# Last stage of the second tile reordered, its last weights placed in a freed buffer, its scaling split over two engines, and the first tile's stores moved into the second tile

**Trace summary.** How to read it: one execution, slowest core, us unless ns; L and a number is a source line. 1 busy time by engine, 2 the same in 40 slices (tenths; PEclk the granted TensorE clock), 3 DMA queues, 4 the chain that set the end, 5 groups by cost and what they waited for, 6 DMA issues and landing times.

```text
span 2733.8 us, 34710 instructions; the slowest of 8 cores (2725.3 to 2733.8 us)
## 1 busy us (share of the span) xinstructions
PE 2669.3 (98%) x12845; PEld 1245.7 (46%) x12845; DVE 820.7 (30%) x1405; ACT 624.9 (23%) x1189; POOL 257.0 (9%) x413
## 2 busy tenths in 40 slices
PE   7999999999999999999999999999999999999997
PEld 3444554444444444444444445444444444444443
DVE  6330563132622122222450008604153112222224
ACT  3221443243111111010121125424311111011112
POOL 1000221100000000000000002210000000000000
PEclk8999999999999999999999999999999999999998
DMA  9745876435455554444996444443544444444474
GB/s 220 150 76 88 138 129 126 78 70 88 75 106 107 106 108 77 77 76 79 260 236 119 77 75 96 101 75 69 96 70 71 77 77 75 80 78 77 78 194 145
DMA packets 81875, 287.00 MB, mean 105 GB/s; under 512 B 9136, under 2 KB 9520, under 8 KB 80432
## 3 DMA queue, kind: packets, MB, share of 16 engines
q0 software_dynamic: 55440, 201.74, 44.8%
q1 hardware_dynamic: 26272, 83.05, 10.0%
HBM read 469.57 MB, written 16.91 MB: 178 GB/s over the span
## 4 chain that ended last, share of the span: by engine, by line
PE 92%; DMA 3%; DVE 2%; issue 1%; ACT 1%; POOL 0%; DVEq 0%; SPq 0%; ACTq 0%; POOLq 0%
PE ps L457 88%; DMA GN<-row 2%; PE ps L613 1%; PE ps L595 1%; DMA row<-IV 1%; DMA OT<-xs 1%; PE ps L633 0%; PE ps L643 0%; PE ps L603 0%; POOL GN L1253 0%; DVE OT L1223 0%; PE ps L666 0%; DVE IV L1069 0%; DVE hT L926 0%; ACT HX L898 0%
## 5 line engine op out<-in xcount | busy, mean ns | idle before, releaser
L457 PE MATMUL ps<-hT,RG 128*128 128x512 bf16 (+1 forms) x7296 | 1630.5, 379 | 3.5 <-ACT AR L852 1.9
L457 PEld LDWEIGHTS ps<-hT,RG 128*128 128x128 bf16 x7296 | 710.8, 98 | 828.3 <-issue 7.1
L457 PE MATMUL ps<-OT,RG 128*128 128x512 bf16 x2048 | 458.3, 379 | 0.0
L1235 POOL DMA_DIRECT2D RG<-wall x384 | 205.0, 537 | 2253.9 <-PE ps L457 2189.3
L1168 DVE TENSOR_TENSOR GN<-ps,GN 128x512 f32<-128x512 f32 x192 | 132.7, 691 | 833.7 <-PE ps L457 830.5
L881 ACT ACTIVATE GN<-ps 128x512 f32<-128x512 f32 x192 | 114.0, 596 | 896.2 <-PE ps L457 896.1
L457 PEld LDWEIGHTS ps<-OT,RG 128*128 128x128 bf16 x2048 | 200.2, 98 | 240.7
L457 PE MATMUL ps<-RG,AR 128*128 128x512 bf16 x1056 | 228.4, 379 | 0.7 <-DVE AR L1175 0.7
L457 PE MATMUL ps<-RG,hT 128*128 128x512 bf16 x1008 | 225.3, 381 | 0.0
L1039 DVE SCALAR_TENSOR_TENSOR AR<-OT 128x384 bf16<-128x384 f32 (+1 forms) x192 | 113.4, 618 | 271.2 <-ACT OT L820 270.2
L457 PEld LDWEIGHTS ps<-RG,AR 128*128 128x128 bf16 x1056 | 103.2, 98 | 125.6 <-issue 1.7
(11 more groups left out here) (145 smaller groups left out, 1115.8 us busy)
## 6 DMA issues: line engine op xcount, KB each, us to landing
RG<-wall POOLq DMA_DIRECT2D x384, 512.0 KB, 6.1
GN<-row SPq DMA_DIRECT2D x32, 512.0 KB, 5.1
OT<-xr SPq DMA_DIRECT2D x16, 1024.0 KB, 16.5
y<-OT SPq DMA_DIRECT2D x32, 512.0 KB, 3.4
OT<-xs SPq DMA_DIRECT2D x8, 1024.0 KB, 10.9
HX<-xr SPq DMA_DIRECT2D x16, 512.0 KB, 6.3
OT<-xt SPq DMA_DIRECT2D x16, 512.0 KB, 21.2
OT<-xh SPq DMA_DIRECT2D x4, 512.0 KB, 7.5
```

The lines of the kernel that those rows point to most:

```text
L457: ins = pe.matmul(psb(b, n), lhsT=lhsT, rhs=rhs, start=(i == 0), stop=(i == total - 1))
L1235: pool.dma_start(out=RG[:, n % NSLOT, :], in_=wall[row * 128:(row + 1) * 128, :]).then_inc(landed[n % NSLOT], 16)
```

**Old kernel.**

| what | us |
|---|---|
| median of 3 runs | 2735.28 (2731.86 to 2739.7) |
| profiled execution, its own time | 2735.3 |
| span of its slowest core (core 6) | 2733.8 |
| spans of the eight cores | 2725.3 to 2733.8 |
| TensorE busy with matmuls | 2669.3 (98% of the span) |
| VectorE busy | 820.7 (30%) |
| ScalarE busy | 624.9 (23%) |
| GpSimd busy | 257.0 (9%) |

**Task.**

```python
h = rmsnorm(x, norm_gain[l])
proj = h @ w_in[l]                                   # (B,S,N_IN)
(q_a, k_a, v_a, z_a, u_b, v_b, z_b, q_c, z_c, gates) = jnp.split(proj, split_idx, axis=-1)
...
merged = (o_a @ w_br_a[l]) * g_a + (o_b @ w_br_b[l]) * g_b + (o_c @ w_br_c[l]) * g_c
x = x + merged @ w_out[l]
...
return rmsnorm(x, final_gain)     # x * rsqrt(mean(x*x) + EPS) * gain, over D_MODEL = 2048
```

**Modification.** Nothing is left out of the computation. In the second tile the groups of the last column block are mixed with those of the third: `OUT_ORDER` gives the order of both tiles. The last eight chunks of weights (`N_RING` on) go to `hT`, whose contents no step of that stage reads, instead of to the ring, with semaphores of their own. The first 1024 columns of a row block are multiplied by the gain on VectorE during the groups of `c` 1 and 2, and by the row's factor on ScalarE at the end; the other 1024 stay with VectorE in one instruction. The last row block is scaled and stored in pieces of 512 columns. The residual of the second tile is loaded in other places, and the gain ahead of part of it. Seven of the eight row blocks of the first tile are stored at steps of the second.

```diff
@@ -94,6 +94,12 @@
     if i >= 15:
         return pv[0] + pv[1] + sc[:q] + den + sc[q:] + last
     return pv[0] + sc[:q] + den + sc[q:q + 1] + pv[1] + sc[q + 1:] + last
+
+
+
+OUT_ORDER = [[(c, tb) for c in range(4) for tb in range(8)],
+             [(c, tb) for c in range(2) for tb in range(8)] + [(2, tb) for tb in range(4)]
+             + [(3, 0), (3, 1), (2, 4), (3, 2), (3, 3), (2, 5), (3, 4), (2, 6), (3, 5), (2, 7), (3, 6), (3, 7)]]
 
 
 def steps(tt):
@@ -178,9 +184,8 @@
                 yield ("nmm", 0)
                 yield ("nmm", 1)
     yield ("outload",)
-    for c in range(4):
-        for tb in range(8):
-            yield ("out", c, tb)
+    for c, tb in OUT_ORDER[tt]:
+        yield ("out", c, tb)
 
 
 def chunks_of(step):
@@ -216,6 +221,7 @@
 
 STREAM = list(dict.fromkeys((tt, n) for tt in range(2) for step in steps(tt) for n in chunks_of(step)))
 CHUNK = {e: i for i, e in enumerate(STREAM)}
+N_RING = len(STREAM) - 8
 WALL = [n for tt, n in STREAM if tt == 0 and n[-1] != "halo"]
 ROW = {n: i for i, n in enumerate(WALL)}
 
@@ -278,6 +284,7 @@
         full = [sem("full%d" % b) for b in range(8)]
         evict = [sem("evict%d" % b) for b in range(8)]
         landed = [sem("landed%d" % i) for i in range(NSLOT)]
+        late_in = [sem("late_in%d" % i) for i in range(8)]
         x0_in = [sem("x0_in%d" % p) for p in range(4)]
         x1_in = [sem("x1_in%d" % p) for p in range(4)]
         xh_in = [sem("xh_in%d" % p) for p in range(4)]
@@ -305,6 +312,7 @@
         xt_in = [sem("xt_in%d" % i) for i in range(8)]
         fg_in = sem("fg_in")
         fq_sq, fq_sum, fq_root, y_set = sem("fq_sq"), sem("fq_sum"), sem("fq_root"), sem("y_set")
+        fq_inv, y_act, gained = sem("fq_inv"), sem("y_act"), sem("gained")
         y_out = [sem("y_out%d" % tb) for tb in range(8)]
 
         BASE = {"AR": AR, "OT": OT, "HX": HX}
@@ -315,6 +323,11 @@
             nb = cols * (4 if dt == F32 else 2)
             v = BASE[buf][:, off // 2:(off + nb) // 2]
             return v.bitcast(F32) if dt == F32 else v
+
+        def late_of(n):
+
+            i = 2 * (n - N_RING)
+            return hT[:, i:i + 2, :].rearrange("p k t -> p (k t)")
 
         def ot_slab(ch, s):
             e0 = ch * 1024 + s * 512
@@ -440,14 +453,18 @@
                 n = CHUNK[(tt, name)]
                 if n not in seen:
                     seen.add(n)
-                    pe.wait_ge(landed[n % NSLOT], 16 * (n // NSLOT + 1))
+                    if n < N_RING:
+                        pe.wait_ge(landed[n % NSLOT], 16 * (n // NSLOT + 1))
+                    else:
+                        pe.wait_ge(late_in[n - N_RING], 16)
                 return n
 
             def stat(n, kc):
                 return RG[:, n % NSLOT, kc * 128:(kc + 1) * 128]
 
             def mov(n, kc):
-                return RG[:, n % NSLOT, (kc % 4) * 512:(kc % 4) * 512 + 512]
+                k0 = (kc % 4) * 512
+                return RG[:, n % NSLOT, k0:k0 + 512] if n < N_RING else late_of(n)[:, k0:k0 + 512]
 
             def part(name, pool, n, i0, i1, total, pair):
 
@@ -893,14 +910,23 @@
                     elif kind == "out":
                         c, tb = step[1:]
                         act.wait_ge(*DONE[("out", tt, c, tb)])
-                        if tt or c or tb:
-                            act.wait_ge(fq_sq, 32 * tt + 8 * c + tb)
+                        nth = 32 * tt + OUT_ORDER[tt].index((c, tb))
+                        if nth > 0:
+                            act.wait_ge(fq_sq, nth)
                         act.activation(out=jk, in_=OTF[:, tb, c * 512:(c + 1) * 512], func=AF.Square,
                                        accum_out=smc("fq", tb * 4 + c)).then_inc(fq_sq, 1)
                         if c == 3:
                             act.wait_ge(fq_sum, 8 * tt + tb + 1)
                             act.activation(out=smc("fst", 3 * tb + 1), in_=smc("fst", 3 * tb), func=AF.Sqrt,
                                            scale=1.0 / D, bias=smc("eps")).then_inc(fq_root, 1)
+                        if c == 3 and tt == 1:
+                            act.wait_ge(fq_inv, tb + 1)
+                            act.wait_ge(gained, 8 + tb + 1)
+                            w = 512 if tb == 7 else 1024
+                            for c0 in range(0, 1024, w):
+                                x_ = OTF[:, tb, c0:c0 + w]
+                                act.activation(out=x_, in_=x_, func=AF.Copy,
+                                               scale=smc("fst", 3 * tb + 2)).then_inc(y_act, 1)
 
         def dve_program(dve):
             own = 0
@@ -1208,25 +1234,39 @@
                             dve.scalar_tensor_tensor(out=hT[:, kc, :], in0=OTF[:, tb, 1024:2048],
                                                      scalar=smc("ng", kc), in1=rstdB, op0=ALU.mult,
                                                      op1=ALU.mult).then_inc(hx, 1)
+                        if tt == 1 and 1 <= c <= 2:
+                            if c == 1 and tb == 0:
+                                dve.wait_ge(fg_in, 32)
+                            dve.wait_ge(fq_sq, 32 + 8 * (c - 1) + tb + 1)
+                            x_ = OTF[:, tb, (c - 1) * 512:c * 512]
+                            dve.tensor_tensor(out=x_, in0=x_, in1=GN[:, (c - 1) * 512:c * 512],
+                                              op=ALU.mult).then_inc(gained, 1)
                         if c == 3:
-                            dve.wait_ge(fq_sq, 32 * tt + 24 + tb + 1)
+                            dve.wait_ge(fq_sq, 32 * tt + OUT_ORDER[tt].index((3, tb)) + 1)
                             dve.tensor_reduce(out=smc("fst", 3 * tb), in_=smc("fq", tb * 4, 4), axis=AX.X,
                                               op=ALU.add).then_inc(fq_sum, 1)
                             dve.wait_ge(fq_root, 8 * tt + tb + 1)
-                            dve.reciprocal(out=smc("fst", 3 * tb + 2), in_=smc("fst", 3 * tb + 1)).then_inc(dve_own, 1)
-                            own += 1
-                            dve.wait_ge(dve_own, own)
-                            if tb == 0:
-                                dve.wait_ge(fg_in, 16 * (tt + 1))
-                            for hf in range(2):
-                                x_ = OTF[:, tb, hf * 1024:(hf + 1) * 1024]
+                            if tt == 0:
+                                dve.reciprocal(out=smc("fst", 3 * tb + 2),
+                                               in_=smc("fst", 3 * tb + 1)).then_inc(dve_own, 1)
+                                own += 1
+                                dve.wait_ge(dve_own, own)
+                                if tb == 0:
+                                    dve.wait_ge(fg_in, 16)
+                            else:
+                                dve.reciprocal(out=smc("fst", 3 * tb + 2),
+                                               in_=smc("fst", 3 * tb + 1)).then_inc(fq_inv, 1)
+                                dve.wait_ge(fq_inv, tb + 1)
+                            first, w = (0, 1024) if tt == 0 else (1024, 512 if tb == 7 else 1024)
+                            for c0 in range(first, 2048, w):
+                                x_ = OTF[:, tb, c0:c0 + w]
                                 dve.scalar_tensor_tensor(out=x_, in0=x_, scalar=smc("fst", 3 * tb + 2),
-                                                         in1=GN[:, hf * 1024:(hf + 1) * 1024], op0=ALU.mult,
+                                                         in1=GN[:, c0:c0 + w], op0=ALU.mult,
                                                          op1=ALU.mult).then_inc(y_set, 1)
 
         def pool_program(pool):
             freed = {}
-            for n in range(len(STREAM) - NSLOT):
+            for n in range(N_RING - NSLOT):
                 freed.setdefault(LAST[n][0], []).append(n + NSLOT)
 
             def load(n):
@@ -1255,6 +1295,13 @@
                     for n in freed.get(now, ()):
                         pool.wait_ge(*LAST[n - NSLOT][1])
                         load(n)
+            for n in range(N_RING, len(STREAM)):
+                if n == N_RING:
+                    pool.wait_ge(*FULL[("out", 1, 0, 3)])
+                elif n == N_RING + 4:
+                    pool.wait_ge(*FULL[("out", 1, 1, 2)])
+                row = ROW[STREAM[n][1]]
+                pool.dma_start(out=late_of(n), in_=wall[row * 128:(row + 1) * 128, :]).then_inc(late_in[n - N_RING], 16)
 
         def sp_program(sp):
             def load_res(tt, c):
@@ -1262,6 +1309,18 @@
                     src = xr_d[tt * 1024 + hb * 512:tt * 1024 + (hb + 1) * 512, c * 512:(c + 1) * 512]
                     sp.dma_start(out=OTF[:, 4 * hb:4 * hb + 4, c * 512:(c + 1) * 512],
                                  in_=src.rearrange("(b p) n -> p b n", p=128)).then_inc(res_in[c][hb], 16)
+
+
+            STORE0 = {("kt", 1, 1): (1, ("kt", 1, 1)), ("kt", 3, 1): (2, ("kt", 3, 1)),
+                      ("v", 5, 3): (3, ("v", 1, 5)), ("v", 8, 3): (4, ("v", 1, 8)),
```

(43 more changed lines are left out.)

**Forecast.** TensorE bounds the kernel to its last product at 2713.5 us, then VectorE; plus 0.4, 2.6, 1.3 and 3.1 the end is 2720.9 instead of 2733.8. So 2735.3 less 12.9 gives 2722.4 us, between 2716 and 2728.

**Effect.** The kernel now needs 0.53% less time.

The changed kernel took 2720.9 us (median of 4 runs, 2719.3 to 2724.8), the kernel before 2735.8 (4 runs, 2731.9 to 2739.7). The ratio is 0.9947 with a 95% interval of 0.9935 to 0.9959: faster by 14.5 us, between 11.2 and 17.8. The prediction was 2722.4, between 2716 and 2728. Executions in which four of the cores or all eight ran at a lower granted clock (0.82 to 0.97, against 0.99 otherwise) are in no time and no ratio of this document.

A forecast was written before the change was run, and what follows sets the result against it.

The forecast's parts named there:

- TensorE has no gap to give: Through the second tile's output stage: TensorE busy without a gap, 87.00 of 87 us, ending at about 2713.5 us.
- the backlog is the path: Behind TensorE's last product: 20 us in which TensorE does nothing and which are VectorE's.
- the period and the backlog: Last column on VectorE: a row block falls from 4.97 to 3.8 us, leaving about 0.4 us of backlog.
- account of the old backlog: Kernel before, last column: VectorE falls behind TensorE by 1.5 us in each of eight blocks.
- Add to scaling: Last column's row block on VectorE: 2.57 us from its add to its scaling, entered in the sum as 2.6.
- the last scaling: End of the second tile: the two short pieces of scaling take 1.3 us.
- the last stores: End of the kernel: 3.1 us until the last store has landed.
- the 7.4 of the sum: Tail behind TensorE's end at 2713.5 us: 0.4 of backlog, 2.6 to the scaling, 1.3 for it, 3.1 for stores.
- the halved scaling: Last column on VectorE: 2.48 us of scaling become one instruction of about 1.24 us.
- the moved transfers: Residual loads, late weights and first tile's stores: work TensorE does not wait for, given no gain.
- warning case: Second tile: seven deferred stores and later residual loads hold up weights, 17.5 us, giving 2740 us; slower by over 0.3%: 0.02.

**Why the prediction was right, and where a term of it was off.**

**The main cause.** VectorE, not TensorE, set the end of the kernel. In the last eight groups of the output stage every group completed a row block, and VectorE needed 4.97 us from one to the next while TensorE made a group in 3.45. Over the seven steps between the eight blocks that is 10.6 us, and the first block was longer by another 1.4, most of it a table load of ScalarE (last section). So the last add came 12.07 us behind the last matmul and the end 20.25 us behind it; this last stretch is the tail. With the change the last add comes 0.44 us behind, and the end 9.02: 11.2 us less on the median core. With both the new order and the split scaling undone, and the rest of the change kept, the last add is 12.07 us behind again, the tail 20.27 us and the time 1.0004 of that before.

**Right: TensorE has no gap to give, and the backlog is the path.** The prediction read 87.00 us of 87 busy, and forecast that only the tail changes. TensorE's last matmul ends at 2708.4 us before and 2708.2 after, on the mean of eight cores.

**Right: the period and the backlog.** It put a block of the last column at 3.8 us instead of 4.97 and the backlog at the end at 0.4 us; the trace has 3.78 and 0.44. Its account of the old backlog, 1.5 us in each of eight blocks, is 12 us as measured, but by luck: there are seven such steps, and it had left out the 1.4 us of the first block. Nothing in its sum hangs on that. Add to scaling was taken over as 2.57 us and is 2.57; the last scaling was put at 1.3 us and is 1.41.

**Off in size: the last stores.** The step that missed is the time for the last stores. The prediction took 3.1 us from the end of the last scaling to the end, from the kernel before. The changed kernel needs 4.6 (median of eight cores), so its tail is 9.0 us and not the 7.4 of the sum. The 3.1 us held for a block whose first half had a lead of 1.24 us over the second. With two engines scaling, both halves, 1 MB, are ready within 0.1 us of each other. With the last row block scaled and stored in one piece of 1024 columns per engine instead of two of 512, the term was 4.30 us, and with one of these two stores of 512 KB left out besides 3.05: 1.25 us are the other store's. The 0.3 us from 4.30 to 4.6 go with the short pieces, in one execution each. SyncE issues the two 0.4 us apart, but the second is issued before the first one's bytes have gone out. On that kernel's slowest core they move without a pause, at 403 GB/s from 2716.4 to 2718.8 us, a rate at which 512 KB take 1.3 us. What was lost is the lead of the first half: in the kernel before, 317 GB/s already moved in the last 0.4 us of the second half's scaling. The Trainium skill, DMA: Bandwidth & Descriptors, section on the anatomy of one DMA, gives about 2.0 us fixed and bytes/436e9 s on top for transfers issued by GpSimd; as an estimate by that page, that is 3.2 us for 512 KB and 1.2 more for the next 512 KB. The stores here are issued by SyncE, and the runs have 3.05 and 1.25 us.

**Not told apart: two remedies for one backlog.** The sum began with the halved scaling and let the new order clear what was left, and did not say what either would bring alone. The runs show two substitutes. With the split scaling alone the tail was 12.57 us (7.7 less than before), with the new order alone 10.16 (10.1 less), with both 9.02 (11.2 less): alone they add up to 17.8, together they bring 11.2. The order alone has the shorter tail, but most of its lead is the stores'. From TensorE's last matmul to the end of the last scaling it was 17.12 us before, 6.94 with the order alone, 7.62 with the split alone and 4.42 with both. The stores behind that took 3.2 us with the order alone and 4.9 with the split alone, whose two halves are ready at once. So on top of the order the split saves 2.5 us of scaling and backlog, pays 1.4 back in the stores, and adds 1.1.

**Right: the moved transfers stall nothing.** The prediction's warning case was that seven deferred stores of the first tile would stall the second by 2.5 us each. They are issued from 1415 to 1500 us, and TensorE is busy for all of 1300 to 1600 us with them and with the stores put back in the first tile, where the tail was 9.04 us. In the kernel that keeps all moved transfers and undoes the order and the split, the time was that of the kernel before.

**Open, and partly luck.** The ratio gives 14.5 us and the tail 11.2. The difference lies inside the ratio's interval (11.2 to 17.8), and no stretch looked at in the two traces shows another gain. The kernel with the first tile's stores put back, which has the same tail, was 11.2 us faster than the kernel before by its ratio and 10.6 by the mean span of all cores. That mean was 2719.5 us for it and 2715.9 for the changed kernel, over 4 executions each, in two different sessions. Whether these 3.6 us come from the session or from the deferred stores is not shown, since the changed kernel was not timed in the second session. The forecast of 2722.4 came within 1.5 us of the measured time because two misses worked against each other: its tail was 1.6 us too short, and the time fell by 3.3 us more than the tail explains. The forecast made no allowance for the scatter of TensorE's end between cores, 9 us wide before and 13 after.

**What to carry to other kernels.**

When the last engine in a chain is slower per item than the one that feeds it, and only for the last items, try mixing those items with cheaper ones as well as making them cheaper: here spreading them brought 10.1 us, halving a step 7.7, both 11.2, so the gains of two such remedies must not be added. Measure such a change by the time from the bottleneck engine's last instruction to the end on every core, which separated 1 us here where the total scatters by several. And when a split makes two outputs ready at once, price the last transfer with all of the bytes that become ready together, not with the last piece's time from the old kernel.

**What the runs showed that was not expected.**

Cutting the last block's scaling and stores into pieces of 512 columns brought nothing that shows. The tail was 9.02 us with them and 8.59 without (8.6 to 10.2 and 8.5 to 9.6 over the cores, one profiled execution each, so the sign isn't settled). VectorE's two short pieces end 4.42 us behind TensorE's last matmul and the whole one 4.29, and SyncE needs 1.80 us for four issues against 0.81 for two.

The first square root of the output stage waits for a table load of ScalarE, which lengthens the first block alone. Before, at 2691 us:

```profile
2691.37 1.28 ACT L902 ACT_TABLE_LOAD   x1 [0.34 <-DVE SM L1213]
```

VectorE's wait for the root was 1.77 us in that block and 0.49 in the next, 1.28 more. The Trainium skill, ScalarE: Activation LUTs, section on what ACT_TABLE_LOAD costs, gives about 1283 ns for the load, which this trace shows, and about 1380 ns of drain beside it. In this wait no such drain shows: it is longer by the load alone.

The prediction did not name it. In the column-by-column order it pushed every later block by its 1.28 us and so was part of the 12.07. In the changed kernel the load stands at 2678.40 us, and by 2697.22 VectorE waits for TensorE again, for 1.52 us, so the cheap groups have absorbed it.
